# Early transfers in a new order, seven row buffers and five PSUM banks for the projections, in a hybrid decoder layer

### What is the reference?

```python
h = rmsnorm(x, g_mix)
q, k, v, u, qm = split(h @ w_in, [512, 1024, 1536, 1792])   # w_in: 1024 x 2048
# A) causal windows with ALiBi, (window, dilation) = (128,1), (512,4), (2048,16),
#    the three outputs merged by their softmax denominators
y_attn = merge([dilated_window_attention(q, k, v, w, d) for w, d in DILATED])
# B) trailing means over 2/4/8/16 tokens minus the token, a 64x64 map per group, a scale
y_pool = einsum(pool(u) - u, w_pool) * pool_scale
# C) attention into 256 memory tokens
km, vm = split(rmsnorm(mem, g_mem) @ w_mem_kv, 2)
y_mem = softmax(qm @ km.T / 8) @ vm
x = x + concat([y_attn, y_pool, y_mem]) @ w_out             # 1024 x 1024
a = relu(rmsnorm(x, g_ffn) @ w_ff1)                         # 1024 x 4096
x = x + (a * a) @ w_ff2                                     # 4096 x 1024
return rmsnorm(x, g_final)
```

### Which lines change?

- `x1` has seven buffers. Blocks 0 to 2 of a tile are loaded at the start of the stretch, and block 3 after the second final norm of the tile before.
- After every mixed stretch the five banks are used, for the output projection and for the next input projection; in the stretches two are used, as before.
- Two row loads instead of six are issued ahead of the first weight piece, and two more once that piece has landed. The pieces of w_in for keys, values and the rest lie in ring places 2, 1 and 0, and the first own tile takes them in the order 3, 2, 1, 0. The conversion of piece 0 stands ahead of the memory weights.
- The rows of tile 5 are loaded before the first own tile's projection, and its three ring loads come together after it; the gains for the two last norms come after the residual rows. Write-backs come one tile later. The scratch for descriptors of dynamic transfers is set to 8192.
- `stage_C` (the copies into `Vd1`) is issued within `stage_B` right after the values. The hooks of `stage_J_pe` in `stage_B` stand later.
- The last multiply of each head is deferred to the next attention item (`posts`, `flush_post`), and the pooling matmul stands after item 50, not 58.

```diff
-NX1 = 5
+NX1 = 7
-    nc = bass.Bass("TRN2", target_bir_lowering=False)
+    nc = bass.Bass("TRN2", target_bir_lowering=False, dynamic_dma_scratch_size=8192)
...
-        for _ in range(4):
+        for _ in range(2):
             halo_issue()
-        T.dma("sp", gm_sem, x1[0][:], gbs[3], writes=[b_x1[0]])
...
         halo_pieces = {}
+        HSLOT = {1: 2, 2: 1, 3: 0}
         for pi in (1, 2):
-            direct_piece(ring[pi][:], [b_ring[pi]], halo_sem[pi], w_in, 512 * pi)
-            halo_pieces[pi] = (ring[pi], b_ring[pi])
+            rp = HSLOT[pi]
+            direct_piece(ring[rp][:], [b_ring[rp]], halo_sem[rp], w_in, 512 * pi)
+            halo_pieces[pi] = (ring[rp], b_ring[rp])
+        T.wait("sp", b_ring[HSLOT[1]].w)
+        for _ in range(2):
+            halo_issue()
         halo_pieces[3] = (ring[0], b_ring[0])
         direct_piece(ring[0][:], [b_ring[0]], halo_sem[0], w_in, 512 * 3)
+        conv_k(P_WIN + 0, w_in, 0)
...
-        conv_k(P_WIN + 0, w_in, 0)
...
-            return [3, 1, 2, 0] if j == NHALO else [0, 1, 2, 3]
+            return [3, 2, 1, 0] if j == NHALO else [0, 1, 2, 3]
...
(stage_B)
-                if own:
+                if own and (j > NHALO or ip == 0):
                     ring_issue()
+                if own and pi == 2:
+                    stage_C(j)
...
+        posts = []
+
+        def flush_post():
+            while posts:
+                posts.pop(0)()
...
-                T.op("dve", lambda: nc.vector.tensor_tensor(out=yT[lo:lo + 64, ychunk, :], in0=of[lo:lo + 64, :],
-                                                            in1=rc[lo:lo + 64, :], op=ALU.mult),
-                     reads=[bo_, brc], writes=[b_yT[ychunk]])
+                posts.append(lambda: T.op(
+                    "dve", lambda: nc.vector.tensor_tensor(out=yT[lo:lo + 64, ychunk, :], in0=of[lo:lo + 64, :],
+                                                           in1=rc[lo:lo + 64, :], op=ALU.mult),
+                    reads=[bo_, brc], writes=[b_yT[ychunk]]))
...
                     if i < n:
                         emit_front(batches[i])
+                    flush_post()
                     if i >= lag:
                         emit_back(batches[i - lag])
...
(stage_L_end)
-            if j + 1 < NT and tc < 3:
-                load_x1(j + 1, tc + 1)
+            if j + 1 < NT and tc == 1:
+                load_x1(j + 1, 3)
...
(slot_mix)
             if first:
                 for tc in range(4):
                     load_x1(j, tc)
+                T.dma("sp", gf_sem, gb_ffn[:], gbs[1])
+                T.dma("sp", gf_sem, gb_fin[:], gbs[2])
+                b_gf.w = (gf_sem.sem, gf_sem.val, "dma")
             else:
-                load_x1(j, 0)
-            if nxt is not None:
+                for tc in range(3):
+                    load_x1(j, tc)
+            if nxt is not None and not first:
                 stage_A_begin(nxt)
...
+                if ai >= n_at:
+                    flush_post()
...
-                if g == 58:
+                if g == 50:
                     while pool_ops:
                         pool_ops.pop(0)()
                     stage_pool_mm(j)
...
-                    gh = {0: lambda: stage_J_pe(0), 1: lambda: stage_J_end(j - 1, 3), 2: lambda: stage_J_pe(1),
-                          4: lambda: stage_J_pe(2), 5: lambda: stage_J_pe(3)}
+                    gh = {2: lambda: stage_J_pe(0), 3: lambda: stage_J_end(j - 1, 3), 5: lambda: stage_J_pe(1),
+                          7: lambda: stage_J_pe(2), 9: lambda: stage_J_pe(3)}
                 stage_B(j, gh)
                 wide["on"] = False
                 if j == NHALO:
-                    T.dma("sp", gf_sem, gb_ffn[:], gbs[1])
-                    T.dma("sp", gf_sem, gb_fin[:], gbs[2])
-                    b_gf.w = (gf_sem.sem, gf_sem.val, "dma")
-                stage_C(j)
+                    for _ in range(3):
+                        ring_issue()
                 slot_mix(j)
+                wide["on"] = True
                 stage_IJ(j)
...
-                if j < 3:
-                    write_back(j + 1)
+                if j == 1:
+                    T.dma("sp", gm_sem, x1[0][:], gbs[3], writes=[b_x1[0]])
+                if 1 <= j <= 3:
+                    write_back(j)
...
                 if j == NHALO - 1:
+                    stage_A_begin(NHALO + 1)
                     u_margin()
```

More of the change, by code:

```diff
@@ L346, in write_back @@
         def write_back(pi):
-            T.dma("sp", conv_sem[P_WIN + pi], sc[P_WIN + pi], ring[pi % 3][:], reads=[b_ring[pi % 3]],
+            T.dma("sp", conv_sem[P_WIN + pi], sc[P_WIN + pi], ring[HSLOT[pi]][:], reads=[b_ring[HSLOT[pi]]],
                   writes=[b_sc_piece[P_WIN + pi]])
         def b_order(j):
-            return [3, 1, 2, 0] if j == NHALO else [0, 1, 2, 3]
+            return [3, 2, 1, 0] if j == NHALO else [0, 1, 2, 3]
         seq = []
@@ L943, in build_nc @@
                     mem_phase()
+        wide["on"] = False
         stage_J_pe(0)
```

### Where does the old version spend its time?

How to read it: one execution, slowest core, us unless ns; L and a number is a source line. 1 busy time by engine, 2 the same in 40 slices (tenths; PEclk the granted TensorE clock), 3 DMA queues, 4 the chain that set the end, 5 groups by cost and what they waited for, 6 DMA issues and landing times.

```text
span 1879.1 us, 30628 instructions; the slowest of 8 cores (1865.3 to 1879.1 us)
## 1 busy us (share of the span) xinstructions
PE 1615.8 (86%) x10130; PEld 857.0 (46%) x10320; DVE 992.0 (53%) x1613; ACT 755.3 (40%) x1481; POOL 64.0 (3%) x111
## 2 busy tenths in 40 slices
PE   3884369799799978999799979998899979997897
PEld 1442344454355533554355524554355435552343
DVE  3552445565456645755556535655466555653434
ACT  2410462455234541555235522555145523453222
POOL 4000000000000000000000010000000000000000
PEclk9987689899799998999899989999899989999899
DMA  9999999333543344432643354424543354235142
GB/s 239 216 126 199 156 116 210 123 136 113 201 156 109 134 163 154 156 129 101 213 141 143 117 172 159 158 91 158 180 149 137 113 179 152 91 139 186 68 179 112
DMA packets 69513, 280.72 MB, mean 149 GB/s; under 512 B 7664, under 2 KB 27376, under 8 KB 46704
## 3 DMA queue, kind: packets, MB, share of 16 engines
q1 hardware_dynamic: 37440, 211.00, 32.3%
q0 software_dynamic: 31920, 67.74, 18.2%
HBM read 278.09 MB, written 39.85 MB: 169 GB/s over the span
## 4 chain that ended last, share of the span: by engine, by line
PE 69%; DMA 13%; DVE 7%; issue 5%; ACT 4%; SPq 1%; another core or an unknown queue 1%; POOL 0%; DVEq 0%; ACTq 0%; POOLq 0%
PE mm L443 33%; PE mm L843 19%; PE ob L681 5%; PE sc L653 5%; DMA out<-x 5%; PE mm L786 3%; DMA ring<-wscratch 2%; DMA ring<-w_in 2%; DMA x<-xh 2%; PE sc L443 2%; ACT tmp L396 2%; PE tp L420 2%; DMA xa<-xh 1%; DVE x L849 1%
## 5 line engine op out<-in xcount | busy, mean ns | idle before, releaser
L443 PE MATMUL mm<-h2T,ring 128*128 128x512 bf16 x2014 | 484.0, 381 | 16.5 <-ACT tmp L830 10.3
L843 PE MATMUL mm<-ring,aT 128*128 128x512 bf16 x1977 | 479.2, 386 | 5.9 <-DVE aT L831 1.2
L655 ACT ACTIVATE P<-sc 128x512 bf16<-128x512 f32 x487 | 283.3, 595 | 223.2 <-PE sc L653 201.6
L443 PEld LDWEIGHTS mm<-h2T,ring 128*128 128x128 bf16 x2088 | 196.9, 98 | 219.9 <-issue 21.0
L843 PEld LDWEIGHTS mm<-ring,aT 128*128 128x128 bf16 x2048 | 195.9, 99 | 217.6 <-issue 30.4
L831 DVE TENSOR_TENSOR aT<-tmp 128x512 bf16<-128x512 f32 x256 | 177.1, 692 | 211.3 <-ACT tmp L830 210.7
L830 ACT ACTIVATE tmp<-mm 128x512 f32<-128x512 f32 x256 | 152.9, 597 | 316.9 <-PE mm L443 305.4
L849 DVE TENSOR_TENSOR x<-x,mm 128x512 f32<-128x512 f32 x256 | 175.5, 685 | 141.6 <-PE mm L843 135.0
L664 DVE TENSOR_TENSOR P<-P,E 128x512 bf16<-128x512 bf16 x448 | 185.8, 421 | 84.3 <-ACT P L655 82.6
L681 PE MATMUL ob<-P,Vd 128*128 128x128 bf16 x1792 | 175.4, 221 | 62.3 <-DVE P L664 61.9
L786 PE MATMUL mm<-ring,yT 128*128 128x512 bf16 x503 | 139.4, 437 | 73.5 <-DVE x L791 59.7
(11 more groups left out here) (95 smaller groups left out, 1195.9 us busy)
## 6 DMA issues: line engine op xcount, KB each, us to landing
ring<-wscratch SPq DMA_DIRECT2D x173, 1024.0 KB, 5.3
wscratch<-w_ff POOLq DMA_DIRECT2D x16, 1024.0 KB, 233.0
out<-x POOLq DMA_DIRECT2D x32, 512.0 KB, 3.7
xa<-xh POOLq DMA_DIRECT2D x24, 512.0 KB, 5.3
x<-xh POOLq DMA_DIRECT2D x24, 512.0 KB, 5.9
x<-xh SPq DMA_DIRECT2D x20, 512.0 KB, 12.4
Vd<-Vd SPq DMA_DIRECT2D x132, 48.0 KB, 2.8
xa<-xh SPq DMA_DIRECT2D x12, 512.0 KB, 13.2
```

Source lines behind the costliest of these rows:

```text
L443: T.op("pe", lambda: nc.tensor.matmul(out_ap, lhsT=l, rhs=r, start=(i == 0), stop=(i == n - 1)), reads=reads, writes=[b_out], mark=(i == n ...
L655: T.op("act", lambda: nc.scalar.activation(out=P_[:], in_=s_, func=AF.Exp, bias=bt.get("bias", 0.0)), reads=[bs_], writes=[bP_])
L843: T.op("pe", lambda: nc.tensor.matmul(m_[:], lhsT=aT[:, fl, tc * 128:(tc + 1) * 128], rhs=pf[:, fl % 4, ch * 512:(ch + 1) * 512], start=(f ...
```

### How long did it take before?

| | before |
|---|---|
| median of 3 runs | 1879.36 us (1878.32 to 1879.92) |
| profiled execution | 1880.18 us; span of its slowest core 1879.1 us |
| TensorE matmul / VectorE / ScalarE busy | 1615.8 / 992.0 / 755.3 us |
| transfers | 280.72 MB, mean 149 GB/s |
| first pieces of w_in, issue to landing | 41.7 us (median of 3) |
| converted feed-forward pieces, issue to landing | 233.0 us (median of 16) |
| TensorE busy, 680 to 710 us (a seam between stretches) | 20.54 of 30 us |
| TensorE busy, 520 to 680 us (within a mixed stretch) | 155.03 of 160 us |

### What was predicted before the run?

TensorE was taken as the bound, busy 1615.8 of 1879.1 us. Seams 95 + start 30 + first weight piece 10 = 135 us, less about 5, gave 1749 us; predicted 1747 us, 8 times in 10 between 1710 and 1795.

### Did it help?

Run time went down by 3.9%.

The changed kernel takes 1805.46 us beside 1879.36 us for the kernel before in the same comparison: ratio 0.9608, 95% interval 0.9589 to 0.9627, 74 us less. In some executions of most of these kernels the cores of one die ran at a clearly lower granted clock and the time was longer; the times here are medians, and the ratios are worked out, without those executions. The profiled execution has a span of 1804.5 us on its slowest core (1795.8 to 1804.5 us); the mean granted clock of TensorE on the median core of each die rose from 0.942 and 0.941 to 0.960 on both.

A forecast was written before the change was run, and what follows sets the result against it.

The forecast's parts named there:

- 95 us at the seams between mixed stretches: Seven seams: late rows, two banks, pooling matmul, slower clock and QB waits total 115 us, of which 90 to 100 counted.
- 40 us at the start: First 350 us: 30 us from ScalarE's row-load wait and 10 us from the first weight piece.
- 5 us taken off for new waits: Whole kernel: about 5 us subtracted from the 135 us sum for waits the change would add.
- The fourth row block: Seams: it still waits for a store, so 90 to 100 us is counted out of 115 us.
- The clock's share in the seams: Output projection: stalls lower the granted clock, matmuls average 437 against 386 ns; 503 x 0.051 = 26 us.
- The wait in front of the pooling matmul: Seams: 23.1 us behind VectorE's adds; issuing at item 50 and deferring the multiply into yT should take most of it.
- the term of 30 out of ScalarE's 44.0 us: First own tile: issuing the queued row load a stage earlier and three weight loads later saves 30 of 44 us.
- 10 us more from the first weight piece: Start: the piece takes 41.7 us to land; fewer transfers beside it save perhaps 10 us.
- a wait for converted weights: Start: transfer engines are full until about 310 us, so part of the 44 us comes back; 30 counted.
- The strongest way to end slower: Start throttled by smaller descriptor space and weight piece; conversions 60 to 80 us later, seams give 50: about 1890 us; slower 0.03.

### Why the forecast had the side right and the time too low

The forecast was 1747 us, range 1710 to 1795 us, from 95 us at the seams between mixed stretches, 40 us at the start and 5 us taken off for new waits (the sum itself gives 1749 us). Measured: 1805.5 us, 74 us less than before, with 84 us from the part with the seams and nothing from the start. The main cause of the 74 us is the pair of extra row buffers: with five of them again, and every other edit in, the kernel took 1873.4 us.

**The seams, counted at 95 us, measured at 84 us: the mechanism was right.** In the kernel before, row blocks 1 to 3 of the next tile were loaded only after stores of the tile before, so VectorE's residual adds waited 76 us for rows, and TensorE 59.7 us for these adds. With seven buffers no add waits for a row, and TensorE's wait for them is gone. Going back to five buffers alone brought 83.0 us of waits for rows and a ratio to the kernel before of 0.9960 (0.9919 to 1.0001), which is not clear of no gain at all. Going back from five PSUM banks to two alone cost 11 us. The rows are the cause, and the banks are worth something only when the rows are there: without them TensorE ran through the output projection and stood 8.74 us in the next input projection instead. The fourth row block, which still waits for a store, cost nothing that the waits of the adds show.

**The clock's share in the seams was counted by a measure that doesn't fit, and came out too high.** The forecast took 503 matmuls of the output projection at 437 ns against 386 ns in the feed-forward, 26 us. These durations overlap: 503 times 437 ns is 220 us, and TensorE was busy with them for 139.4 us. On cores with all 512 matmuls on record this busy time fell from 141.7 to 124.2 us, so the term is 17.5 us. That it is the clock is borne out by a seam in the traces: TensorE's granted clock was 0.78 from 680 to 710 us before (core 1) and 0.94 from 671 to 701 us after. The down-projection's matmuls went from 386 to 379 ns as well, but this didn't come from the rows or the banks: with the pooling matmul and the multiply at their old places and seven buffers it is still 386 ns. Their busy time fell by 11.9 us, and 17.5 + 11.9 us is the whole 29 us by which TensorE's busy time fell.

**The wait in front of the pooling matmul, 23.1 us, was taken as mostly removable, and nothing of it shows in the time.** Moving the matmul from item 50 back to 58 of the stretch and the multiply back to its old place left the kernel no slower, at 1800.1 us. At the old place the pooling matmul waits for an add to free one of the two banks, 3.3 us for each seam. At the new one the next feed-forward group waits 2.2 us for ScalarE to free the bank of the pooling result, and the down-projection and the output projection wait 11.2 us more for adds than they do with the old places. That took back the 12 us by which the down-projection's matmuls got faster. The step that failed is to read a wait as removable without asking what will wait for what in the new place.

**The start, counted at 40 us, gave nothing: this is most of the miss.** The step that failed is the term of 30 out of ScalarE's 44.0 us, with 10 us more from the first weight piece: it took most of what is won at the first own tile as won for the whole, and gave back only 14 us as a wait for converted weights. The next wait of the same engine on the same path, for the rows of tile 6, was not in the sum. The early part came as forecast. ScalarE's wait for tile 5's rows fell from 44.0 to 13.1 us, and on the slowest core of each kernel TensorE reached the first feed-forward groups that wait for ScalarE at 305.5 us instead of 333.1 us, near 28 us earlier. But there ScalarE, which works in order, has to normalise the rows of tile 6 first, and these rows, behind all weight conversions on GpSimd's queue, landed no earlier than before. ScalarE stood 46.5 us for them, and TensorE 34 to 46 us on all eight cores. In the kernel before this stall was nearly hidden, since TensorE came to that point so late that it stood 2.3 to 10.3 us there on three cores and not at all on the other five. With all edits of the start undone the kernel takes 1801.5 us, and the first down-projection comes 8.0 us earlier. The 41.7 us that the forecast gave to the first weight piece is the median of three pieces; it fell to 26.0 us, and the first piece itself went from 24.1 to 17.4 us on core 2. Both were lost in the same place.

**Why it was lost: the rows of tile 6 stand at the end of one queue, behind conversions that nobody needs yet.** Two runs measured it. With tile 6's rows on SyncE's queue the kernel took 1786.8 us, 18.7 us less, and ScalarE's wait was 27.4 us instead of 42.8 us on that core. With four of sixteen conversions issued after these rows as well, it took 1778.7 us and the wait was 12.3 us. So the place in one queue held about 19 us of the 40 that had been counted. The four conversions held another 20 us of the first down-projection's time (320.3 against 340.4 us), of which 8 us show in the whole time, and these are not clear of the noise. The transfer engines are full until about 305 us before and 320 us after, and no longer at the end of the stall, with a busy share of 0.64 from 330 to 335 us and 0.13 from 345 to 350 us; so their capacity alone doesn't explain why the rows landed as late as 348 us, and why the queue drains so slowly at its end stays open.

**The strongest way to end slower, a start throttled by the smaller descriptor scratch, did not come.** GpSimd was blocked more in issuing conversions (206.8 us in 13 waits before 340 us, against 44.0 us in 4), but with the small scratch and the old start order the first down-projection came at 349.5 us, beside 348.0 us before. Nothing else was held up by it: the rows of tile 6, next on the same queue, were issued at 229 us in the changed kernel and at 245.5 us before.

### What carries over to other kernels?

When an engine waits for an add that waits for a load that waits for a store, give the load a buffer of its own first; more PSUM banks ahead of it only move the stall. Where a wait at the start is removed, follow the same in-order engine to its next transfer, and ask on which queue and behind what that one stands. Count such a saving only up to the time at which that transfer lands. And price a stall's slower clock by the busy time of the matmuls, not by their number times their duration, since the durations overlap.

### What was not expected of the hardware?

- A scratch of 8192 for descriptors of transfers from GpSimd cost nothing measurable. GpSimd runs less far ahead with it (conversions landed 134.4 us after their issue in the median instead of 233.0 us), and with the old start order the first down-projection stood at 349.5 against 348.0 us.
- A 512 KB load issued by GpSimd at 229 us behind converting transfers landed after 119.3 us. The same load from SyncE, issued 71 us later while the transfer engines were still full, landed after 29.5 us, so that ScalarE went on near 17 us earlier on the median core.
- TensorE's granted clock stood at 0.50 through the 45 us stall, and the first 8 matmuls behind it took 3.56 us against 1.89 us for 8 at full clock.
